# Swapping the feature halves of queries and keys by transfers inside SBUF instead of a matmul

### What is the reference?

```python
def apply_rope(x, tables):              # first block: heads of 128 features, halves of 64
    cos, sin = tables
    x1, x2 = jnp.split(x, 2, axis=-1)
    return jnp.concatenate([x1 * cos - x2 * sin, x2 * cos + x1 * sin], axis=-1)

def apply_axial_rope(x, tables):        # second block: heads of 64, each half of 32 rotated by itself
    cos_r, sin_r, cos_c, sin_c = tables
    half = DIFF_HEAD_DIM // 2
    return jnp.concatenate([rotate_half(x[..., :half], cos_r, sin_r),
                            rotate_half(x[..., half:], cos_c, sin_c)], axis=-1)
...
q = apply_axial_rope(rms_norm_2(p[..., O_Q:O_K].reshape(...), q_norm_w), rope_tables)
k = apply_axial_rope(rms_norm_2(p[..., O_K:O_V].reshape(...), k_norm_w), rope_tables)
```

### What does the change do?

The permutation matmul of the 26 query and key groups is gone. The partner features are brought by transfers from SBUF to SBUF, issued on the sync queue, into `swapped`, which is the memory of the tile `pool_sums`: two transfers of 64 partitions for a group of the first block, eight of 16 partitions for one of the second. Each swap stands behind the load of a certain weight slot on that queue, and waits there for the group to be out of PSUM, for the key to be normed, and for the rotation before it to be done. VectorE's rotation waits for the transfers and reads `swapped` from SBUF. The rotations of the query groups come one slot later; those of the key groups stay where they were.

```diff
--- before.py
+++ after.py
@@ -123,7 +123,7 @@
             add("apply", layer=layer, name="ada")
             at["apply"] += KC
 
-        q_heads = {7: ("q", 0, 0), 8: ("q", 0, 1), 9: ("q", 1, 0), 10: ("q", 1, 1), 12: ("q", 2, 0), 13: ("q", 2, 1)}
+        q_heads = {7: ("q", 0, 0), 8: ("q", 1, 0), 9: ("q", 0, 1), 11: ("q", 1, 1), 12: ("q", 2, 0), 14: ("q", 2, 1)}
         if layer < 2:
             linear("q", layer, 2, toks, "feat", "copy", "Q", heads=q_heads, ahead=5, ada=2)
             linear("kv", layer, 1, ALL, "kv", "copy", "KV", ada=1, heads=all_stages({0: ("q", 3), 1: ("k", 0)}))
@@ -345,6 +345,7 @@
                     FREE.append((freed_dve, nd))
 
 
+        SWAPS, SWAP_DMAS = {}, [0]
         HEAD_AT, KNORMS, GROUP_FREED, HEADS_DONE, KROOTS_DONE, FD_AT = {}, [0], [], {}, {}, {}
         for ph in PH:
             FD_AT[ph["at"]["slot"]] = ph["at"]["fd"]
@@ -358,6 +359,16 @@
                         HEADS_DONE[ph["layer"]] = len(GROUP_FREED)
                         KROOTS_DONE[ph["layer"]] = KNORMS[-1]
 
+        for ph in PH:
+            if ph["kind"] != "linear":
+                continue
+            for k, (kind, j, st) in ph["heads"].items():
+
+                if (kind, st) == ("k", 2) or (kind, st) == ("q", 0):
+                    e = HEAD_AT[(ph["layer"], kind, j)]
+                    SWAPS[ph["at"]["slot"] + k + (RAW if kind == "q" and j == 1 else RAW - 1)] = (ph["layer"], kind, j, e)
+        for e, layer in enumerate(sorted(v[0] for v in SWAPS.values())):
+            SWAP_DMAS.append(SWAP_DMAS[-1] + (2 if layer < 2 else 8))
         PARTS, n_parts = [], 0
         for ph in PH:
             PARTS.append(n_parts)
@@ -381,6 +392,7 @@
             return tmp[:, XS[t % 4], :]
 
         gained = pool_s[:, :, 0:S]
+        swapped = pool_s[:, :, 0:S]
 
         def opens(ph, i):
 
@@ -438,6 +450,21 @@
                 if n >= RAW:
                     sp.wait_ge(slot_used, n - RAW + 1)
                 sp.dma_start(raw[:, n % RAW, :], ws[n, :, :]).then_inc(raw_landed[n % RAW], 16)
+                if n in SWAPS:
+                    swap(*SWAPS[n])
+
+            def swap(layer, kind, j, e):
+
+                sp.wait_ge(freed_dve, GROUP_FREED[e])
+                if kind == "k":
+                    sp.wait_ge(k_normed, KNORMS[e] + 1)
+                if e > 0:
+                    sp.wait_ge(roped, e)
+                buf = {"q": (Q, G), "k": (kb, k2)}[kind][layer // 2]
+                half = 64 if layer < 2 else 16
+                for p in range(0, P, half):
+                    sp.dma_start(swapped[p:p + half, :, :], buf[p ^ half:(p ^ half) + half, 2 * j:2 * j + 2, LAT]
+                                 ).then_inc(perm_done, 16)
 
             def unit(u):
 
@@ -1016,16 +1043,16 @@
                     own()
                     scale = HD ** -0.5 if layer < 2 else 64 ** -0.5
                     nc.vector.tensor_scalar(v(q_rs), v(q_rs), scale, None, ALU.mult).then_inc(q_scaled, 1)
-                if s == (3 if kind == "k" else 1):
-
-                    dve.wait_ge(perm_done, e + 1)
+                if s == (3 if kind == "k" else 2 if j == 3 else 1):
+
+                    dve.wait_ge(perm_done, 16 * SWAP_DMAS[e + 1])
                     x = buf[:, 2 * j:2 * j + 2, LAT]
 
                     if e > 0:
                         dve.wait_ge(roped, e)
                     if layer >= 2:
                         dve.wait_ge(rope_in, 16)
-                    rotate(x, B[:, :].rearrange("p (t n) -> p t n", t=2),
+                    rotate(x, swapped,
                            tmp[:, 4, :].rearrange("p (t n) -> p t n", t=2), ropeA, 2).then_inc(roped, 1)
 
             def rotate(x, other, scratch, table, tiles):
@@ -1492,15 +1519,6 @@
                             ins = nc.tensor.matmul(SC[:, t, :], ONES if comps == 1 else ONES64, tmp[:, t, :],
                                                    start=True, stop=True)
                     ins.then_inc(sums_done, 1)
-                if s == (3 if kind == "k" else 0):
-                    if kind == "k":
-                        pe.wait_ge(k_normed, KNORMS[e] + 1)
-
-                    if e > 0:
-                        pe.wait_ge(roped, e)
-                    pe.wait_ge(freed_dve, GROUP_FREED[e])
-                    nc.tensor.matmul(B[:, :], PERM_HEADS[layer // 2], buf[:, 2 * j:2 * j + 2, LAT],
-                                     start=True, stop=True).then_inc(perm_done, 1)
 
             def att_score_pair(a, s, ring):
 
```

### What does the profiler show before the change?

One profiled execution on the slowest core, in us unless ns is written; L12 is line 12 of the kernel. 1 busy time (PEld: TensorE's weight loads), 2 busy tenths in 40 slices (PEclk: granted clock), 3 DMA queues, 4 the chain that ended last, 5 costly groups with the idle time before them and its releaser, 6 DMA issues. The chain is left out here.

```text
span 3182.6 us, 41299 instructions
## 1 busy us (share of the span) xinstructions
PE 3018.7 (95%) x17364; PEld 2389.7 (75%) x17364; DVE 1578.2 (50%) x2497; ACT 1022.4 (32%) x1513; POOL 102.0 (3%) x157
## 2 busy tenths in 40 slices
PE   5899999999998999999889999999989989999988
PEld 4477777786776787887777779666767768897888
DVE  1334433355434553455555472555574355738574
ACT  2222233324312333333332221334442133215453
POOL 0000000000000000000000000430000000004000
PEclk6899999999998999999999999999999989999999
DMA  6844333321544643741854444323355533222455
GB/s 275 331 152 153 134 137 119 113 91 49 192 172 169 217 170 123 266 135 67 297 206 163 158 159 159 137 88 141 134 173 187 180 118 113 80 93 93 139 168 170
DMA packets 120136, 495.11 MB, mean 156 GB/s; under 512 B 11792, under 2 KB 30480, under 8 KB 95120
## 3 DMA queue, kind: packets, MB, share of 16 engines
q1 hardware_dynamic: 99648, 463.51, 40.9%
q10 hardware_dynamic: 20304, 28.97, 2.6%
HBM read 484.05 MB, written 8.39 MB: 155 GB/s over the span
## 5 line engine op out<-in xcount | busy, mean ns | idle before, releaser
L1357 PE MATMUL products<-h_high,w_high 128*128 128x512 f32 (+1 forms) x3424 | 1254.7, 366 | 78.9 <-DVE h_low L968 24.6
L1357 PE MATMUL products<-h_low,w_high 128*128 128x512 f32 (+1 forms) x3424 | 1187.8, 347 | 0.0
L1357 PE MATMUL products<-h_high,w_low 128*128 128x512 f32 (+1 forms) x3424 | 1187.8, 347 | 0.0
L867 DVE TENSOR_TENSOR w_low<-w_raw,w_high 128x1024 fp32r<-128x1024 f32 x500 | 614.7, 1231 | 817.2 <-ACT w_high L542 814.6
L542 ACT CAST w_high<-w_raw 128x1024 fp32r<-128x1024 f32 x500 | 522.6, 1046 | 1367.7 <-PE products L1357 1308.3
L1357 PEld LDWEIGHTS products<-h_high,w_high 128*128 128x128 f32 x3424 | 656.4, 192 | 328.2 <-issue 199.7
L1357 PEld LDWEIGHTS products<-h_low,w_high 128*128 128x128 f32 x3424 | 658.2, 192 | 80.7 <-issue 12.9
L1357 PEld LDWEIGHTS products<-h_high,w_low 128*128 128x128 f32 x3424 | 656.5, 192 | 81.3
L1357 PE MATMUL products<-w_high,h_high 128*128 128x256 f32 x640 | 184.1, 288 | 0.5 <-issue 0.5
L1357 PE MATMUL products<-w_high,h_low 128*128 128x256 f32 x640 | 181.1, 283 | 0.0
L1357 PE MATMUL products<-w_low,h_high 128*128 128x256 f32 x640 | 181.1, 283 | 0.0
(11 more groups left out here) (213 smaller groups left out, 2690.2 us busy)
## 6 DMA issues: line engine op xcount, KB each, us to landing
w_raw<-w_slots SPq DMA_DIRECT2D x500, 512.0 KB, 3.5
ada_w<-ada_slots SPq DMA_DIRECT2D x174, 1024.0 KB, 6.3
mix_b<-ada_slots SPq DMA_DIRECT2D x18, 1024.0 KB, 10.2
x_residual<-x ACTq DMA_DIRECT2D x2, 4096.0 KB, 23.0
x_scratch<-x_residual ACTq DMA_DIRECT2D x3, 2048.0 KB, 7.8
x_residual<-x_scratch ACTq DMA_DIRECT2D x3, 2048.0 KB, 9.3
x_residual<-ctx ACTq DMA_DIRECT2D x2, 2048.0 KB, 15.7
out<-x_residual ACTq DMA_DIRECT2D x1, 2048.0 KB, 7.8
```

The lines of the kernel that those rows point to most:

```text
L867: nc.vector.tensor_tensor(wlo[:, n % SPL, :], raw[:, n % RAW, :], whi[:, n % SPL, :].bitcast(F32), ALU.subtract).then_inc(low_done, 1)
L1357: ins = nc.tensor.matmul(o, a, b, start=first and q == 0, stop=last and q == 2, skip_group_check=skip)
```

### What were the times without the change?

| | |
|---|---|
| time, median of 3 runs | 3188.78 us (3182.37 to 3189.15) |
| time of the profiled execution | 3184.33 us |
| its span | 3182.6 us |
| TensorE busy | 3018.7 us (95%) |
| TensorE weight loads busy | 2389.7 us (75%) |
| VectorE busy | 1578.2 us (50%) |
| ScalarE busy | 1022.4 us (32%) |
| DMA traffic | 495.11 MB, mean 156 GB/s |
| granted TensorE clock | 0.97 of full speed |

### What did the forecast say?

TensorE was taken to set the pace, waiting only for weights VectorE splits. Of 22 us removed, 18 groups keep 0.85 us each, 15 us, and eight key groups gain about nothing: 3188.8 - 15 = 3174 us, range 3163 to 3188.

### What happened to the run time?

New time over old: 0.9985, so close to no change.

| | kernel before | changed kernel |
|---|---|---|
| time, median of 12 runs each | 3187.96 us | 3181.14 us (3174.65 to 3186.34) |
| ratio | | 0.9985, 95% interval 0.9978 to 0.9992: 4.8 us less |
| span of the profiled execution | 3182.6 us | 3179.6 us |
| DMA traffic | 495.11 MB | 501.95 MB |

The account below looks back on a forecast made before the run.

Parts of the forecast that it names:

- what a permutation matmul costs: TensorE, 26 query and key group swaps: each costs about 0.85 us, all on its path, so 22 us are removed.
- the first block: First block's query groups and two key groups, two transfers each: no wait expected, each group keeps its 0.85 us.
- the time of an issue: Sync queue, second block's key groups: eight issues of 0.33 us, a weight load's time, end at 1822.6.
- The landing: Second block's key transfers: estimated 2 us to land, against 3.5 us for a weight slot; rotation 1 us late.
- four raw buffers cover a held queue: Weight loads behind the swaps: next load issued some 5 us late, but four raw buffers should cover it.
- the key groups lose nothing more than they win: Second block's 8 key groups: rotation, evacuation and weight split 1 us late, eating the 0.85 us; gain about nothing.
- The strongest other side: Transfers 3 us late, weight split starved: 8 groups lose 3 us or more, 24 against 15, about 3198 us; slower 0.15.

### Why the gain was a third of the forecast

**The main cause: eight short transfers per group keep the sync queue for over 5 us.** In the second block each of the 16 groups is swapped by eight transfers of 16 partitions, and each issue takes 0.59 us. With two transfers per group, the same bytes and the same waits on the queue, the kernel took 3161.2 us, 23 us below the one before, against 4.8 us for the change as it is. (Two transfers of 64 partitions bring the wrong partner in the second block; this measures the cause and is not a mended kernel.) The loss has two ways. Weight loads stand behind the eight issues on the same queue, and the last of the eight lands 7 us behind the norm, on which the rotation of the keys waits.

**Right: what a permutation matmul costs.** The forecast read 0.85 us of TensorE from the distance of neighbouring matmuls, on the path in all 26 groups, 22 us in all. With matmuls and transfers both taken away the kernel was 27 us faster (0.9914, interval 0.9899 to 0.9929), and the rotary stretches were 24.5 us shorter, 0.94 us a group. (A rotary stretch is the time between the starts of the same two ScalarE casts, around the rotary work of a layer's queries or keys, in the profiled execution.)

**Right: the first block.** Two transfers per group there, and the gain of 0.85 us each: 9.5 us in the two stretches of layers 0 and 1, and 8.9 us in the whole when the change was made in the first block alone. That is at least as much as the whole change gives. The forecast for these ten groups was 8.5 us.

**Wrong: the time of an issue.** The forecast took 0.33 us, read from a weight load, for the issue of a swap, so 2.6 us for eight. The row of the changed kernel says 0.59 us, and eight took 5.67 us with their gaps. The rotation of the keys starts 3.5 us later than before, not 1 us. The landing was not the error: 2 us were estimated from issue to landing and 2.0 us measured. A weight load of 128 partitions from HBM was the nearest row, but not the same form of transfer; which part of the form costs the 0.26 us, no run separates. The Trainium skill, page DMA: Bandwidth & Descriptors, section Rules for kernel authors, advises to coalesce small transfers, and says that below 64 KB one pays mostly overhead; the transfers of the second block are 32 KB (16 partitions of 2 KB) and the case agrees, with 0.59 us of issue each whether they carry 32 KB or the 128 KB of the first block. The Trainium skill, page Perfetto Trace Analysis, section DMA Instruction — HWDGE, says that the DMA engines' data movement is not in the recorded time of an issue. The trace agrees: the recorded time of an issue is 0.59 us, the landing comes 2.0 us behind its start in the median, and the rotation starts 1.44 us behind the end of the eighth issue.

**Wrong: four raw buffers cover a held queue.** The forecast gave layer 3's query groups their full 0.85 us. Their projection has 256 tokens instead of 512, so a slot passes in about 4 us (16 slots in 66.7 us) against 6.6 us in layer 2 (105.9 us). Four groups in such a stretch, each with 5 us of issues, starve ScalarE. The timeline of the changed kernel there:

```profile
2646.16 1.04 ACT L569 CAST w_high<-w_raw 128x1024 fp32r<-128x1024 f32 x1 [5.74 <-DMA w_raw<-w_slots]
...
2647.76 1.87 PE L1510 MATMUL scores<-consts,tmp 128*128 128x2 f32 x8 [2.71 <-ACT tmp L592]
...
2649.16 5.87 SPq L466 DMA_DIRECT2D pool_sums<-mix_b  x8
...
2655.07 5.72 SPq L452 DMA_DIRECT2D w_raw<-w_slots  x4
...
2658.76 1.05 ACT L569 CAST w_high<-w_raw 128x1024 fp32r<-128x1024 f32 x1 [2.94 <-DMA w_raw<-w_slots]
```

ScalarE waits 5.74 us for a weight load, TensorE then 2.71 us for ScalarE; the next loads go out behind the next eight issues, four at once, and ScalarE waits again. With the eight issues kept and only the wait for landing taken away, this stretch was as long as in the changed kernel (70.9 and 70.2 us, 63.6 with matmuls and transfers both taken away). TensorE's idle time and its clock account for the 6.6 us: it idles 6.1 us in this stretch against 2.7 us without swaps, and 6.8 us more of it run at half the granted clock, which costs about 3 us (an estimate from matmuls 0.21 us apart there and 0.12 us elsewhere).

**Wrong: the key groups lose nothing more than they win.** The 3.5 us of delay are more than the 0.85 us that a group wins. VectorE runs its list in order, so the evacuation (the move of the next group out of PSUM) and the weight split come behind the late rotation, and TensorE waits for the split, twice in layer 3's keys, 2.41 and 2.28 us. In layer 3 the key stretch took 128.3 us, 122.1 without the wait for landing, 120.6 without swaps: 6 of its 7.7 us are landing. Of these 7.7 us 4.4 us are idle time of TensorE (5.6 against 1.2 us), and about 3 us are its clock, which was at half for 3.4 us at the end of each of the two waits (an estimate from matmuls 0.43 us apart behind the first wait and 0.23 us elsewhere). The forecast had no term for the clock. In layer 2 it took 129.4, 128.6 and 125.1 us: there most of the 4.2 us is the held queue. The two ways do not add up: in the second block the changed kernel is 18 us longer than without swaps, with the queue held alone it is 11 us, with the swaps issued by GpSimd, so that only landing is late, 13 us.

**What the second block does in sum.** Its 16 matmuls cost 13 us (its four stretches before against those without swaps), its transfers 18 us. So the change loses 5 us there and wins 9.5 us in the first block, where the forecast had 6.8 us won and nothing lost in the second block. Fewer transfers take the loss away, another queue does not: with the swaps moved to GpSimd's queue, at 0.51 us an issue, the kernel took 3179.8 us (0.9979, interval 0.997 to 0.9989), not told apart from the change. The Trainium skill, page DMA: Bandwidth & Descriptors, section Rules for kernel authors, says that spreading transfers over the queues does not help bandwidth and only saves time of issuing. This run shows the second half: ScalarE's waits for weight loads fell from 74.7 us to 19.9 us, while the keys still waited for eight issues in a row, 51.5 us against 47.7 us. What the page says of bandwidth, no run here tests.

**The strongest other side** was named as transfers that land 3 us late and a held queue that starves the weight split. That is what happened, at 3.5 us, but the price put on it, 24 us over eight key groups, was too high: both key stretches together lost 4.9 us to before, and 3.5 us were lost in layer 3's queries, where the forecast had seen no danger.

### What carries over to other kernels?

Price a transfer by the issue of its own form times their number, and put that beside the time that the queue's next load can wait: here eight issues of 0.59 us took what a matmul of 0.85 us gave. Take the slack of buffers from the fastest stretch in which the change acts, not from the one whose timeline was read: the same 5 us were harmless at 6.6 us a slot for layer 2's queries and cost 7 us at 4 us a slot for layer 3's. They were not harmless for layer 2's keys (128.6 us with the queue held alone, 125.1 us without swaps); why the keys there and not the queries, no run separates. Where a consumer waits for the last of several transfers, number counts for more than bytes.

### What did the runs show of the hardware?

An issue on the sync queue took 0.59 to 0.60 us for a transfer inside SBUF, at 16 partitions as at 64, and 0.33 us for a weight load of 512 KB, so its time does not follow the bytes. On GpSimd the issues of 16 partitions took 0.51 us, those of 64 partitions 0.59 us.

Short idle times of TensorE can also cost it clock. The windows of the changed kernel around the wait above (us, busy time and count of TensorE, its weight loads, VectorE, ScalarE and GpSimd, then the granted clock, DMA share, GB/s):

```profile
2634.00:2646.00 12.00, 11.04 (x93) 10.84 (x91) 7.37 (x9) 2.09 (x2) 0.00 (x0) 1.00 0.53 170
2646.00:2650.00 4.00, 2.24 (x10) 2.24 (x11) 2.76 (x3) 2.48 (x3) 0.00 (x0) 0.67 0.51 202
2650.00:2654.00 4.00, 4.00 (x21) 4.00 (x20) 0.26 (x1) 0.00 (x0) 0.00 (x0) 0.50 0.18 38
2654.00:2658.00 4.00, 4.00 (x35) 4.00 (x35) 2.15 (x3) 1.05 (x1) 0.00 (x0) 0.98 0.53 161
```

Behind the 2.71 us in which it waited, TensorE ran at 0.50, the lower of its two levels (1.2 GHz), and did 21 matmuls in 4 us against 35 in the next 4 us at 0.98. The same behind the 2.41 us wait in layer 3's keys, with matmuls of twice the columns:

```profile
2719.00:2722.40 3.40, 3.40 (x10) 2.65 (x9) 3.37 (x1) 0.00 (x0) 0.00 (x0) 0.50 0.00 0
2722.50:2725.90 3.40, 3.40 (x16) 2.81 (x15) 3.37 (x2) 0.61 (x1) 0.00 (x0) 1.00 0.00 0
```

Not every such wait does it: with the queue held but no wait for landing, TensorE waited 2.53 us at the same place of layer 3's queries, and the granted clock behind it stayed at 1.00, with matmuls 0.12 us apart. Over layer 3's queries the granted clock was 0.90, against 0.97 before, 0.97 with two transfers and 0.95 without any swap; a piece at the lower level stands at the head of this stretch in all four, 3.4 or 6.8 us long, and the piece above comes on top of it.
